# One hybrid layer with a top-2 mixture of experts: weights laid in one run per partition, and the expert loop pipelined by one pair

**Profile.** One profiled execution on the slowest core, in us unless ns is written; L12 is line 12 of the kernel. 1 busy time (PEld: TensorE's weight loads), 2 busy tenths in 40 slices (PEclk: granted clock), 3 DMA queues, 4 the chain that ended last, 5 costly groups with the idle time before them and its releaser, 6 DMA issues.

```text
span 1667.5 us, 20696 instructions
## 1 busy us (share of the span) xinstructions
PE 1575.8 (95%) x8498; PEld 900.1 (54%) x8498; DVE 303.9 (18%) x582; ACT 191.9 (12%) x355; POOL 16.1 (1%) x29
## 2 busy tenths in 40 slices
PE   7999999999999999999999999898898998998898
PEld 3344688884446455455455465464464554553443
DVE  0006243107012102102102102112012011021011
ACT  1101122000022111101101101101001111010200
POOL 0001100000000000000000000000000000000000
PEclk9999999999999999999999999999999999999999
DMA  9724544564447999999999999999999999999700
GB/s 324 269 79 134 171 132 149 169 195 150 151 161 250 387 387 387 387 387 387 387 387 387 387 387 387 387 387 387 387 387 387 387 387 387 387 387 393 286 27 25
DMA packets 224606, 498.81 MB, mean 299 GB/s; under 512 B 8520, under 2 KB 8680, under 8 KB 222016
## 3 DMA queue, kind: packets, MB, share of 16 engines
q1 hardware_dynamic: 222688, 492.86, 81.7%
q0 software_dynamic: 976, 2.63, 0.8%
q10 hardware_dynamic: 912, 2.90, 0.5%
HBM read 494.68 MB, written 3.67 MB: 299 GB/s over the span
## 4 chain that ended last, share of the span: by engine, by line
PE 84%; DMA 11%; DVE 2%; issue 1%; SPq 1%; ACT 0%; DVEq 0%; ACTq 0%
PE ps L1257 21%; PE ps L1274 14%; PE ps L1101 10%; DMA ring<-in_w 8%; PE ps L1088 8%; PE ps L1223 7%; PE ps L1234 7%; PE ps L1141 7%; PE ps L1309 7%; DMA ring<-in_w_in 3%; PE ps L1011 1%; PE ps L964 1%; SPq L333 1%; DVE work L901 0%; DVE work L898 0%
## 5 line engine op out<-in xcount | busy, mean ns | idle before, releaser
L1257 PE MATMUL ps<-ring,xT 128*64 128x256 f32 x4096 | 456.1, 381 | 0.0
L1257 PEld LDWEIGHTS ps<-ring,xT 128*64 128x64 f32 x4096 | 288.3, 137 | 147.2 <-issue 2.7
L1274 PE MATMUL ps<-ring,work 128*64 128x512 f32 x1024 | 249.3, 634 | 20.1 <-DMA ring<-in_w 15.6
L1088 PE MATMUL ps<-ring,xT 128*128 128x512 f32 x384 | 171.6, 608 | 4.5 <-DMA ring<-in_w_in 3.5
L1274 PEld LDWEIGHTS ps<-ring,work 128*64 128x64 f32 x1024 | 80.3, 144 | 174.9 <-issue 174.9
L1101 PE MATMUL ps<-xT,ring 128*128 128x256 f32 x768 | 171.7, 379 | 0.0
L1101 PEld LDWEIGHTS ps<-xT,ring 128*128 128x128 f32 x768 | 143.1, 190 | 18.6
L1223 PE MATMUL ps<-work,xn 128*128 128x128 f32 x1024 | 126.9, 280 | 26.1 <-DVE work L901 26.1
L917 DVE TENSOR_TENSOR h<-ps,h 128x512 f32<-128x512 f32 x128 | 88.5, 691 | 317.6 <-PE ps L1234 317.6
L1223 PEld LDWEIGHTS ps<-work,xn 128*128 128x128 f32 x1024 | 118.0, 192 | 51.3 <-DVE h L917 38.5
L1088 PEld LDWEIGHTS ps<-ring,xT 128*128 128x128 f32 x384 | 74.3, 195 | 98.0 <-issue 93.7
(11 more groups left out here) (174 smaller groups left out, 505.0 us busy)
## 6 DMA issues: line engine op xcount, KB each, us to landing
ring<-in_w SPq DMA_DIRECT2D x384, 1024.0 KB, 14.2
ring<-in_w_in SPq DMA_DIRECT2D x32, 768.0 KB, 4.3
ring<-in_w_in SPq DMA_DIRECT2D x16, 1024.0 KB, 28.9
ring<-in_w_o SPq DMA_DIRECT2D x16, 1024.0 KB, 5.4
ring<-in_w_ple_gate SPq DMA_DIRECT2D x16, 1024.0 KB, 15.5
ring<-in_w_in SPq DMA_DIRECT2D x16, 512.0 KB, 3.9
xT<-in_xT SPq DMA_DIRECT2D x4, 512.0 KB, 9.5
h<-in_x SPq DMA_DIRECT2D x2, 1024.0 KB, 45.2
```

The costliest lines, as they stand in the source:

```text
L1088: m = nc.tensor.matmul(ps[:, b, :], xT[:, k, t * P:(t + 1) * P], w[:, n * 512:(n + 1) * 512], start=(k == 0), stop=(k == KT - 1))
L1257: m = nc.tensor.matmul(ps[SLOTS * half:SLOTS * (half + 1), 2 + 2 * e + w, 0:SUB], xg[:, k, SLOTS * e:SLOTS * (e + 1)], rows[:, kk, SUB * h ...
L1274: m = nc.tensor.matmul(ps[SLOTS * e:SLOTS * (e + 1), 4 + c, :], hidT[:, e, k % 2, SLOTS * (k // 2):SLOTS * (k // 2 + 1)], rows[e][:, k, :] ...
```

**Starting point.**

| what | value |
|---|---|
| median of 3 runs | 1667.94 us |
| the profiled execution: its own time, its span | 1669.3 us, 1667.5 us |
| TensorE busy | 1575.8 us (95%) |
| VectorE, ScalarE busy | 303.9 us, 191.9 us |
| DMA moved | 498.81 MB, 224606 packets |
| expert loop, from the first gather (L1223) to the last add of a scatter (L917) | 512.0 to 1541.1 us |
| one pair late in the loop | 65.0 us |

**Task.**

```python
def hierarchical_moe(xn, w_group, b_group, w_expert, b_expert, w1, w3, w2):
    t = xn.reshape(-1, shape[-1])
    group_logits = xf @ w_group + b_group                     # 4 groups
    g = jnp.argmax(group_logits, axis=-1)
    p_g = jnp.take_along_axis(group_probs, g[:, None], axis=1)[:, 0]
    expert_logits = (xf @ w_expert + b_expert).reshape(n_tok, N_GROUPS, EXPERTS_PER_GROUP)
    in_group = jnp.take_along_axis(expert_logits, g[:, None, None], axis=1)[:, 0]
    top_v, top_i = lax.top_k(in_group, TOP_K)                 # 2 of the 8 in the group
    w_top = jax.nn.softmax(top_v, axis=-1) * p_g[:, None]
    expert_id = g[:, None] * EXPERTS_PER_GROUP + top_i
    combine = jnp.sum(jax.nn.one_hot(expert_id, N_EXPERTS) * w_top[..., None], axis=1)
    out = jnp.zeros_like(t)
    for e in range(N_EXPERTS):                                # 32
        hid = jax.nn.silu(t @ w1[e]) * (t @ w3[e])            # w1, w3: 2048 x 512
        out = out + combine[:, e:e + 1] * (hid @ w2[e])       # w2: 512 x 2048
    return out.reshape(shape)

# in the layer
h = h + jnp.concatenate([attn_out, conv_out], axis=-1) @ w_o[i]
hn = rms_norm(h, g_ffn[i])
h = h + hierarchical_moe(hn, ...)
gate = jax.nn.sigmoid(rms_norm(h, g_ple[i]) @ w_ple_gate[i])
h = h + gate * (p[i] @ w_ple_proj[i])
```

**Patch.** Weights: the host lays the experts' weights (`moe`), `w_o` (`wo`) and the gate's (`gate`) out by unit, so that each unit is one run of 8 KB per partition. Loop: a pair's selection is built one pair ahead, while the units of the pair before are multiplied; its whole gather comes after the last `w3` unit of the pair before and ahead of the transposes of the hidden product. Then come the `w2` products of all four chunks, and after them the scatter of all four. The first gather stands ahead of the loop, and the last pair behind it as code of its own. Banks of PSUM and credits of semaphores are shifted to fit. The further passes change in the same way.

```diff
@@ -51,7 +51,7 @@
 SLOTS = 64
 PAIRS = EXPERTS // 2
 PASSES = S // SLOTS
-CREDIT = 1
+CREDIT = 3
...
-        wo_v = a["w_o"][0].rearrange("(u k p) n -> u p k n", k=2, p=P)
-        gate_v = a["w_ple_gate"][0].rearrange("(u k p) n -> u p k n", k=2, p=P)
 
         def dense_source(name, k):
             for c, c0, n in CHUNKS:
                 if c == name:
                     return a["w_in"][0, k * P:(k + 1) * P, c0:c0 + n]
-            half = int(name[2])
-            return wo_v[k, :, :, half * 1024:half * 1024 + 1024]
-
-
-        w13 = {n: a[n][0].rearrange("e (u k p) f -> e u p k f", k=4, p=P) for n in ("w1", "w3")}
-        w2_v = a["w2"][0].rearrange("e (k p) n -> e p k n", p=P)
+            return a["wo"][int(name[2]), k].rearrange("p (k n) -> p k n", k=2)
         def moe_source(i, u):
-            if u < 16:
-                e, name, uu = u // 8, ("w1", "w3")[u // 4 % 2], u % 4
-                src = w13[name][bass.ds(2 * i + e, 1), uu] if not isinstance(i, int) else w13[name][2 * i + e:2 * i + e + 1, uu]
-            else:
-                c, e = (u - 16) // 2, u % 2
-                sl = bass.ds(2 * i + e, 1) if not isinstance(i, int) else slice(2 * i + e, 2 * i + e + 1)
-                src = w2_v[sl, :, :, c * 512:(c + 1) * 512]
-            return src.rearrange("e p k f -> (e p) k f")
+
+            pair = slice(i, i + 1) if isinstance(i, int) else bass.ds(i, 1)
+            return a["moe"][pair, u].rearrange("i p (k f) -> (i p) k f", k=4)
...
-                sp.dma_start(as_rows(slot, 2), gate_v[k, :, :, half * 1024:half * 1024 + 1024])\
+                sp.dma_start(as_rows(slot, 2), a["gate"][n // 8, n % 8].rearrange("p (k n) -> p k n", k=2))\
...
@@ -581,8 +569,9 @@
                 for e in range(2):
                     act.wait_ge(s["unit"], CREDIT + PAIR_UNITS * i + 8 * e + 4)
                     nc.scalar.activation(silu[:, e, :], ps[:, 2 + 2 * e, 0:SUB], ACT.Silu).then_inc(s["silu"], 1)
+                for e in range(2):
                     act.wait_ge(s["hT"], 2 * i + e + 1)
-                    nc.scalar.activation(hidT[:, e, :, :], ps[:, e, 0:SUB].rearrange("p (j n) -> p j n", j=2), ACT.Copy)\
+                    nc.scalar.activation(hidT[:, e, :, :], ps[:, 2 + 2 * e, 0:SUB].rearrange("p (j n) -> p j n", j=2), ACT.Copy)\
...
-            def experts(s, i, pair):
-
+            def select(s, i, pair):
 
                 dve.wait_ge(s["selT"], CREDIT + i)
...
+            def evac_gathered(s, i):
+
                 for m in range(4):
                     dve.wait_ge(s["gath"], 4 * i + m + 1)
                     gain = cols[:, R_FFN + 4 * m:R_FFN + 4 * m + 4].unsqueeze(2).to_broadcast([P, 4, P])
                     nc.vector.tensor_tensor(xg[:, 4 * m:4 * m + 4, :], ps[:, m % 2, :].rearrange("p (k s) -> p k s", k=4),
                                             gain, ALU.mult).then_inc(s["xg"], 1)
+
+            def experts(s, i, pair, last):
+
+                if not last:
+                    select(s, i + 1, pair + 1)
                 for e in range(2):
                     dve.wait_ge(s["silu"], 2 * i + e + 1)
...
                     nc.vector.tensor_tensor(hid[:, e, :], ps[:, 3 + 2 * e, 0:SUB], silu[:, e, :], ALU.mult).then_inc(s["hid"], 1)
+                if not last:
+                    evac_gathered(s, i + 1)
                 for c in range(8):
                     t, c0 = c % 2, c // 2 * 512
                     dve.wait_ge(s["scat"], 8 * i + c + 1)
                     hb = h[:, t, c0:c0 + 512]
-                    nc.vector.tensor_tensor(hb, ps[:, c % 4, :], hb, ALU.add).then_inc(s["add"], 1)
-
-            with nc.vector.Fori(0, PAIRS) as i:
-                experts(main, i, i)
+                    nc.vector.tensor_tensor(hb, ps[:, (c + 2) % 4, :], hb, ALU.add).then_inc(s["add"], 1)
+
+            select(main, 0, 0)
+            evac_gathered(main, 0)
+            with nc.vector.Fori(0, PAIRS - 1) as i:
+                experts(main, i, i, False)
+            experts(main, PAIRS - 1, PAIRS - 1, True)
...
+            def gather(s, i):
+
+                pe.wait_ge(s["sel"], 2 * i + 2)
+                for m4 in range(4):
                     if m4 >= 2:
                         pe.wait_ge(s["xg"], 4 * i + (m4 - 1))
...
-                        nc.tensor.matmul(ps[:, n % 4, :], selwT[:, t * P:(t + 1) * P], y[:, c * 512:(c + 1) * 512],
+                        nc.tensor.matmul(ps[:, (n + 2) % 4, :], selwT[:, t * P:(t + 1) * P], y[:, c * 512:(c + 1) * 512],
                                          start=True, stop=True).then_inc(s["scat"], 1)
 
+                pe.wait_ge(s_ple_sb, 8)
                 pe.wait_ge(s["sel"], 2 * i + 2)
-                pe.wait_ge(s["add"], CREDIT + 8 * i)
-                gather(0)
-
+                for t in range(T):
+                    m = nc.tensor.transpose(ps[:, 6, t * P:(t + 1) * P], selw[:, t, :], ident[:])
+                m.then_inc(s["selT"], 1)
+                pe.wait_ge(s["add"], CREDIT + 8 * i - 2)
                 for e in range(2):
                     for w in range(2):
                         for uu in range(4):
                             if e == 0 and w == 0:
-                                if uu < 3:
-                                    gather(uu + 1)
-                                else:
-                                    pe.wait_ge(s_ple_sb, 8)
-                                    for t in range(T):
-                                        m = nc.tensor.transpose(ps[:, 6, t * P:(t + 1) * P], selw[:, t, :], ident[:])
-                                    m.then_inc(s["selT"], 1)
                                 pe.wait_ge(s["xg"], 4 * i + (uu + 1))
                             rows = unit(8 * e + 4 * w + uu)
...
@@ -1259,13 +1260,17 @@
                                                          start=(k == 0), stop=(k == KT - 1))
                             m.then_inc(s["unit"], 1)
 
+                if not last:
+                    gather(s, i + 1)
                 for e in range(2):
                     pe.wait_ge(s["hid"], 2 * i + e + 1)
                     for j in range(2):
-                        m = nc.tensor.transpose(ps[:, e, j * P:(j + 1) * P], hid[:, e, j * P:(j + 1) * P], ident[:])
+                        m = nc.tensor.transpose(ps[:, 2 + 2 * e, j * P:(j + 1) * P], hid[:, e, j * P:(j + 1) * P], ident[:])
                     m.then_inc(s["hT"], 1)
                 pe.wait_ge(s["selT_sb"], i + 1)
                 pe.wait_ge(s["hT_sb"], 2 * i + 2)
+                if not last:
+                    pe.wait_ge(s["xg"], 4 * i + 8)
 
                 for c in range(4):
                     rows = [unit(16 + 2 * c + e) for e in range(2)]
@@ -1276,18 +1281,22 @@
                                                  start=(k == 0), stop=(k == 3))
                             if k == 3:
                                 m.then_inc(s["unit"], 1)
-                    if c >= 1:
-                        scatter(c - 1)
-                scatter(3)
-
-            with nc.tensor.Fori(0, PAIRS) as i:
-                experts(main, moe_in, i)
+                for c in range(4):
+                    scatter(c)
+
+            gather(main, 0)
+            with nc.tensor.Fori(0, PAIRS - 1) as i:
+                experts(main, moe_in, i, False)
+            experts(main, moe_in, PAIRS - 1, True)
...
+def expert_units(w1, w3, w2):
+
+    units = np.empty((PAIRS, PAIR_UNITS, P, ROW), np.float32)
+    for e in range(2):
+        for j, w in enumerate((w1, w3)):
+            v = w[e::2].reshape(PAIRS, 4, 4, P, 512).transpose(0, 1, 3, 2, 4)
+            units[:, 8 * e + 4 * j:8 * e + 4 * j + 4] = v.reshape(PAIRS, 4, P, ROW)
+        v = w2[e::2].reshape(PAIRS, 4, P, 4, 512).transpose(0, 3, 2, 1, 4)
+        units[:, 16 + e::2] = v.reshape(PAIRS, 4, P, ROW)
+    return units
+
+
+def square_units(w):
+
+    return np.ascontiguousarray(w.reshape(8, 2, P, 2, 1024).transpose(3, 0, 2, 1, 4)).reshape(2, 8, P, ROW)
...
+    laid["moe"] = expert_units(i["w1"][0], i["w3"][0], i["w2"][0])
+    laid["wo"], laid["gate"] = square_units(i["w_o"][0]), square_units(i["w_ple_gate"][0])
```

More of the change, by code:

```diff
@@ L389, in _ @@
                     sp.wait_ge(s_gate, n - RING + 1)
-                half, k = n // 8, n % 8
                 if n == 0:
@@ L885, in _ @@
             dve.wait_ge(s_most, 1)
-            def experts(s, i, pair):
+            def select(s, i, pair):
                 dve.wait_ge(s["selT"], CREDIT + i)
                 def spread(x):
-                    ap = x[:, :, bass.ds(2 * pair, 2)]
+                    ap = x[:, :, slice(2 * pair, 2 * pair + 2) if isinstance(pair, int) else bass.ds(2 * pair, 2)]
                     return ap.unsqueeze(3).to_broadcast([P, T, 2, SLOTS])
@@ L929, in _ @@
                     dve.wait_ge(s_pos, turn)
-                    with nc.vector.Fori(0, PAIRS) as i:
-                        experts(over, PAIRS * (turn - 1) + i, i)
+                    base_i = PAIRS * (turn - 1)
+                    select(over, base_i, 0)
```

(20 more changed lines are left out.)

**Predicted.** The prediction took the sixteen expert pairs to be bound by their loads: 1667.9 us, minus 59 us for faster loads with 8 KB runs, plus 7 us given back, makes 1616 us, range 1602 to 1634.

**After the run.** New time over old: 0.9515, so faster.

| | before | after |
|---|---|---|
| median | 1667.81 us (4 runs, 1665.57 to 1669.71) | 1586.79 us (4 runs, 1585.76 to 1587.71) |
| ratio, 95% interval | | 0.9515, 0.9498 to 0.9531 |
| profiled execution: time, span | 1669.3, 1667.5 us | 1585.76, 1584.0 us |
| first gather to last add of a scatter | 1029.1 us | 949.5 us |
| one pair late in the loop | 65.0 us | 59.6 us |

The kernel is 81 us faster, and 79.6 us of the 83.5 us between the two spans lie in the expert loop. The last load of expert weights that TensorE waited for landed at 1516.5 us before and lands at 1445.8 us now.

What follows compares the result with a forecast made beforehand.

Steps and rivals of the forecast that it cites:

- That the loads bind and the order alone brings nothing: Expert loop: loads set 65.0 us a pair at 387 GB/s; removing selection and hidden-product waits alone only lengthens weight waits.
- The rate of the loads: Expert weight loads: 8 KB runs raise the rate from 387 to 411 GB/s.
- the term: Loads of 372 expert units, 390 MB: 1008 us at 387 GB/s become 949 us at 411, 59 us less.
- What TensorE needs for a pair: Expert loop, new order: 59.1 us plus about 0.5 us of wait, 59.6 us against the loads' 61.2 us.
- The waits for the selection and for the hidden product: TensorE's waits in the expert loop, 26.1 and 20.7 us, 1.7 and 1.3 us a pair: hidden by the new order.
- the one for the copy of the transposed product: TensorE's wait for the transposed hidden product, about 0.5 us a pair: not hidden by the new order.
- the low end of the range: 1602 us, if 8 KB runs pass 411 GB/s, down to TensorE's own 59.6 us a pair.
- What is given back: Expert loop: first slot free about 4 us later at its start; 3 us for the last pair as own code.
- The other side: Expert loads stay at 387 GB/s whatever their runs, 65.0 us a pair; 1675 us; chance of slower 0.03.

**Why the prediction was right in its mechanism and wrong in its size.**

The forecast was 1616 us, in a range of 1602 to 1634; measured was 1586.79 us, 81 us faster than before (ratio 0.9515, 0.9498 to 0.9531). The main cause: the expert weights come in runs of 8 KB in place of 2 KB, which raises the rate of the loads from 387 to 422 GB/s in a loop that the loads bind, and the new order makes TensorE quick enough to keep up with them. A pair of experts fell from 65.0 to 59.6 us.

**That the loads bind and the order alone brings nothing: right.** With the new loop order and the experts' old 2 KB runs the kernel took 1670.51 us (ratio 1.0025, 1.0014 to 1.0037); the rate stayed at 387 GB/s, and TensorE stood 86.1 us in waits for weights (69.1 + 17.0). With the 8 KB runs for the experts alone and the old order it took 1649.92 us (ratio 0.9893), and TensorE no longer waited for weights at all. One half brings 17 us, the other costs 4, and together they bring 81: a pair takes the longer of two times, so each half is worth little while the other stays.

| kernel | pair: loads | pair: TensorE | median |
|---|---|---|---|
| before | 65.0 us | 62.5 to 64.2 us | 1667.8 us |
| 8 KB runs, old order | 59.6 us | 62.5 to 64.2 us | 1649.9 us |
| 2 KB runs, new order | 65.0 us | 57.6 us | 1670.5 us |
| after | 59.6 us | 57.6 us | 1586.8 us |

The times of the loads are those of the two kernels in which the loads bind. Those of TensorE come from two kernels in which it never waits for weights: 62.5 to 64.2 us from the old order with 8 KB runs (the forecast had 62.6 us), 57.6 us from the new order with half of each unit loaded.

**The rate of the loads, forecast as 411 GB/s: this is the step that failed.** It was read from stretches of the old trace with runs of 4 KB or with 4 and 8 KB mixed, and taken to hold for 8 KB. For the 372 units that are not there ahead of the loop, 390 MB, 411 GB/s make 949 us and 422 GB/s make 924 us: the term was -59 us and should have been -84 us. With that alone changed the sum, 1667.9 - 84 + 7, is 1591 us. With the same blocks laid in 4 KB runs the kernel ran at 410 GB/s and took 1613.66 us, which is about what was forecast: it was a forecast for runs of 4 KB. The trace of the kernel before could have given more, for it has rates at two run lengths. At 387 GB/s each of 16 engines takes 84.7 ns for a run of 2 KB; at 406 GB/s, the rate of the gate's 4 KB runs from 1540 to 1550 us, 161.4 ns; the same step for each further 2 KB gives 314.8 ns for 8 KB, 416 GB/s, and a sum of 1604 us. The two stretches beside that one, also of the gate's 4 KB runs before the change, even show 411 and 410 GB/s (the last number):

```profile
1535.00:1540.00 5.00, 5.00 (x16) 1.72 (x12) 1.88 (x3) 0.60 (x1) 0.00 (x0) 1.00 1.03 411
...
1550.00:1560.00 10.00, 10.00 (x28) 4.91 (x27) 0.69 (x1) 1.44 (x4) 0.00 (x0) 0.95 1.03 410
```

With 410 GB/s for 4 KB the same step gives 423 GB/s for 8 KB, which is what was measured within 1. So the trace of before already had 4 KB runs at the 411 GB/s that the forecast took for 8 KB.

It is the length of a run that counts: 387, 410 and 422 GB/s for 2, 4 and 8 KB fit a fixed cost of 9.4 ns a run and engine and 27.2 GB/s beyond it. With the 8 KB runs laid 192 KB apart the kernel took the same 1585.78 us at the same 422 GB/s, so that a unit is one block in memory brings nothing, and the kernel with 4 KB runs kept the block and lost the rate. The Trainium skill, in "DMA: Bandwidth & Descriptors", section "Why small descriptors are slow (HBM only)", names such a fixed cost, about 3 cycles a packet beside 32 bytes a cycle. By its figures, a run taken as one packet, 8 KB would beat 2 KB by (256/259) / (64/67) = 1.035, an estimate; measured was 422/387 = 1.090, so the direction agrees and the cost here is about 2.7 times as large (9.4 ns against 3 cycles at the page's 850 MHz, 3.5 ns).

**What TensorE needs for a pair, forecast as 59.6 us: 2 us too high.** With only half of every unit loaded, so that TensorE never waits for weights, a pair took 57.6 us and the kernel 1561.75 us. In the old order a pair of TensorE's work took, from its chain with 8 KB runs, 62.5 us:

| part of a pair | old order | new order |
|---|---|---|
| gather | 7.79 us | 7.34 us |
| `w1`, `w3` | 28.24 us | 27.78 us |
| transpose of the selection | 0.37 us | 0.22 us |
| transposes of the hidden product, with the waits around them | 2.63 us | 1.26 us |
| `w2` | 14.25 us | 13.95 us |
| scatter | 7.47 us | 7.06 us |
| wait for the selection | 1.73 us | 0 |

The waits for the selection and for the hidden product fell as forecast; the one for the copy of the transposed product is 0.8 us, not 0.5. That gather and units, and `w2` and scatter, no longer alternate shortens the products themselves by 1.8 us a pair (gather, `w1` and `w3`, selection, `w2`, scatter: 58.12 to 56.35 us), which the forecast did not have. The margin over the loads is 2.0 us a pair, and 26.8 us over the loop; with the 59.6 us of the forecast there would have been none.

This miss did not move the result, since the loads themselves came out at 59.6 us a pair. **But the low end of the range, 1602 us, did not follow from the bound named for it.** At 59.6 us a pair the forecast's own sum gives 1667.9 - 84 + 7 = 1591 us, 11 us below that end.

**What is given back, forecast as 4 + 3 us: the first right, the second wrong.** The first slot comes free 9.1 us after the first gather begins instead of 5.4 us, 3.7 us later. The last pair as code of its own cost nothing that shows: the issue time on leaving the loop was 5.85 us before and 5.73 us after.

**The other side, slower at 1675 us if run length did not matter,** is what the new order with the old runs shows in small: no gain, and the late first slot to pay, 1670.51 us.

**Some 4 us lie ahead of the loop and are not explained.** In the profiled executions the first gather begins at 507.9 us in place of 512.0 us. Of this 1.4 us is there at 57 us, where the first long row of `w_in` products begins after a load (57.3 and 55.9 us), and 2.7 us come in that row: between 40 and 60 us the granted clock was 0.90 before and 1.00 after, and the same 176 products took 78.5 and 75.8 us. All five profiled executions with the new loop (which also share the new layout of `w_o` and of the gate) had the high clock there, and the two with the old loop had 0.90 and 0.92, though the change touches no work before the `w_o` stage, which begins near 400 us. Ten executions of the kernel before differ among themselves by as much, 1665.37 to 1669.68 us. By the spans of the profiled executions the new order with 2 KB runs is 0.4 us faster than the kernel before (1667.1 against 1667.5 us), by the medians 3.6 us slower, so outside the profiled executions the 4 us hardly show. That leans towards chance, but it stays open. The new layout of `w_o` and the gate shortened no products: 96 products of the `w_o` stage take 41.20 us in both kernels, and 192 of the gate 82.42 us in both.

**What to carry to other kernels.**

In a stage that its loads bind, look at the length of the contiguous runs and not only at the bytes or at the DMA share, which read full at 387 GB/s and at 422. Two rates at two run lengths gave a fixed cost per run, and from it the rate at a third (410 GB/s at 4 KB, forecast and measured); a rate read at 4 KB is not the rate at 8 KB. And where two resources lie within a few per cent of each other, as 65.0 and 62.5 us here, forecast the pair of times for each combination: faster loads alone brought 17 us and the shorter TensorE path alone nothing, both 81 us.

**What the runs showed of the hardware.**

- The rates of the loads, 387, 410 and 422 GB/s at runs of 2, 4 and 8 KB, fit a cost of 9.4 ns a run on each of the 16 DMA engines beside 27.2 GB/s of data. The Trainium skill, in "DMA: Bandwidth & Descriptors", section "Specifications", puts the ceiling of the fabric at 435 GB/s for 16 engines; 16 x 27.2 = 435 from the three rates agrees with it. The same table's limit of about 358 GB/s for HBM and one core did not bind here, where one core ran alone and its loads held 422 GB/s.
- Short waits can be followed by a lower clock that costs as much again. With the old order and 8 KB runs, TensorE's waits of 1.3 and 0.5 us around a transpose came before a granted clock of 0.50 (1.2 GHz) in one pair looked at closely, where 32 products took 8.78 us in place of 7.09; so they did in ten pairs of 16, though the waits stand in all. In the new order one wait of 0.8 us is left there, and the clock stayed at 1.00 from 530 us to the end of the loop. In the kernel before, products of `w2` took 632 ns on average against 593 ns after, and this was hidden under the loads.
- Alternating two kinds of products on TensorE cost time without any wait between them: 58.12 us a pair against 56.35 us for the same products in longer stretches, both at a granted clock of 1.00.
